# Repeated transposes of the identity ahead of TensorE's waits at stage boundaries

**Profiler page.** One profiled execution on the slowest core, in us unless ns is written; L12 is line 12 of the kernel. 1 busy time (PEld: TensorE's weight loads), 2 busy tenths in 40 slices (PEclk: granted clock), 3 DMA queues, 4 the chain that ended last, 5 costly groups with the idle time before them and its releaser, 6 DMA issues. The chain is left out here.

```text
span 1201.7 us, 16410 instructions
## 1 busy us (share of the span) xinstructions
PE 1039.8 (87%) x5483; PEld 872.5 (73%) x5483; DVE 736.9 (61%) x1148; ACT 709.5 (59%) x1219; POOL 229.9 (19%) x592
## 2 busy tenths in 40 slices
PE   7999997478999999975999754799999999946996
PEld 5899996367878788864878643578787787735884
DVE  6355555357676767745434376468888888825554
ACT  7566666257677777745332253367778777726654
POOL 3633432041212021000000054022123222110000
PEclk9999998679999999996999769799999999987998
DMA  8210100200000000008332288379999999929343
GB/s 284 92 32 27 32 10 10 63 1 1 1 1 19 1 17 0 19 17 283 135 129 105 88 322 306 127 238 386 386 377 397 376 391 382 380 53 350 123 148 115
DMA packets 80254, 186.94 MB, mean 156 GB/s; under 512 B 7182, under 2 KB 17433, under 8 KB 80194
## 3 DMA queue, kind: packets, MB, share of 16 engines
q1 hardware_dynamic: 74128, 169.30, 38.1%
q0 software_dynamic: 4608, 16.78, 5.5%
q10 hardware_dynamic: 1458, 0.11, 0.1%
HBM read 156.79 MB, written 31.47 MB: 157 GB/s over the span
## 5 line engine op out<-in xcount | busy, mean ns | idle before, releaser
L2103 DVE TENSOR_TENSOR ex_w_lo<-ex_raw,ex_w_hi 128x2048 fp32r<-128x2048 f32 x90 | 202.6, 2289 | 52.7 <-ACT ex_w_hi L2051 52.7
L2051 ACT ACTIVATE ex_w_hi<-ex_raw 128x2048 fp32r<-128x2048 f32 x90 | 167.9, 1908 | 13.3 <-PE ex_gp L1988 9.2
L1290 ACT ACTIVATE la_pt_hi<-la_turned 128x512 fp32r<-128x512 f32 x128 | 70.8, 596 | 48.8 <-PE la_turned L1172 47.8
L1426 DVE TENSOR_TENSOR la_pt_lo<-la_turned,la_pt_hi 128x512 fp32r<-128x512 f32 x128 | 82.4, 685 | 27.4 <-ACT la_pt_hi L1290 26.8
L1418 DVE TENSOR_REDUCE la_mx<-la_score 128x1 f32<-128x1024 f32 x64 | 77.7, 1214 | 3.9 <-PE la_score L1163 3.9
L1282 ACT ACTIVATE la_probs<-la_score,la_nm 128x1024 f32<-128x1024 f32 x64 | 71.6, 1119 | 8.1 <-DVE la_nm L1420 8.0
L1172 PE MATMUL la_turned<-ident,la_probs 128*128 128x128 f32 x512 | 69.8, 275 | 5.3 <-DVE la_qk_lo L1413 2.9
L1172 PEld LDWEIGHTS la_turned<-ident,la_probs 128*128 128x128 f32 x512 | 58.5, 142 | 17.3 <-DVE la_qk_lo L1413 6.4
L559 PE MATMUL mx_prod<-mx_w_hi,mx_xT_hi 128*128 128x512 f32 (+2 forms) x192 | 69.5, 362 | 0.1
L561 PE MATMUL mx_prod<-mx_w_hi,mx_xT_lo 128*128 128x512 f32 (+2 forms) x192 | 66.2, 345 | 0.0
L560 PE MATMUL mx_prod<-mx_w_lo,mx_xT_hi 128*128 128x512 f32 (+2 forms) x192 | 66.2, 345 | 0.0
(11 more groups left out here) (321 smaller groups left out, 2901.7 us busy)
## 6 DMA issues: line engine op xcount, KB each, us to landing
ex_raw<-in_w_e_gate_dram SPq DMA_DIRECT2D x32, 1024.0 KB, 13.3
ex_raw<-in_w_e_up_dram SPq DMA_DIRECT2D x32, 1024.0 KB, 13.2
ex_raw<-in_w_e_down_dram SPq DMA_DIRECT2D x32, 1024.0 KB, 12.7
mx_rows<-in_x_dram SPq DMA_DIRECT2D x8, 512.0 KB, 3.6
oq_rows<-y SPq DMA_DIRECT2D x8, 512.0 KB, 6.1
oq_w_raw<-in_w_out_dram SPq DMA_DIRECT2D x16, 256.0 KB, 8.5
op_res<-in_x_dram SPq DMA_DIRECT2D x8, 512.0 KB, 4.6
x_acc<-op_xo SPq DMA_DIRECT2D x8, 512.0 KB, 2.8
```

The source lines that it names most:

```text
L1290: act.activation(pt_hi[:, g % 2, 4 * b:4 * b + 4, j * P:(j + 1) * P], bank(u, b, last)[:, :].rearrange("p (k q) -> p k q", k=4), ACT.Copy) ...
L1426: dve.tensor_tensor(here(pt_lo), bank(u, b, last)[:, :].rearrange("p (k q) -> p k q", k=4), view32(here(pt_hi)), ALU.subtract).then_inc(lo ...
L2051: act.activation(w_hi[:, u, :], raw[:, u, :], ACT.Copy).then_inc(hi_ready[u], 1)
L2103: dve.tensor_tensor(w_lo[:, u, :], raw[:, u, :], view32(w_hi[:, u, :]), ALU.subtract).then_inc(lo_ready[u], 1)
```

**Starting point.**

- median of 3 runs: 1201.62 us (1201.33 to 1202.77)
- profiled execution, its time / its span: 1203.84 us / 1201.7 us
- TensorE busy (matmuls): 1039.8 us, 87%
- mean granted clock: 0.932

**Reference program.**

```python
h = rms_norm(x, norm_mix_g[i])
z = h @ w_in[i]                                  # 1024 x 1024 @ 1024 x 1184
ya = window_gqa(qa, ka, va, sink[i], rel_bias)   # 8 heads, +-128 tokens
yb = mla(c_q, c_kv, k_rope, positions, ...)      # 8 heads, all positions
y = jnp.concatenate([rms_norm(ya, g_out_a[i]), rms_norm(yb, g_out_b[i])], axis=-1)
x = x + y @ w_out[i]
h = rms_norm(x, norm_ffn_g[i])
x = x + ec_moe(h, w_router[i], w_e_gate[i], w_e_up[i], w_e_down[i])
gate = jax.nn.sigmoid(rms_norm(x, norm_ple_g[i]) @ w_ple_gate[i])
x = x + gate * (p[i] @ w_ple_proj[i])
return rms_norm(x, final_norm_g)
```

**Patch.** A helper issues n transposes of the identity matrix into a PSUM bank that nobody is using at that point; nothing reads what they write and they signal nothing. It is called at ten places of TensorE's program; the two in `project` run twice, in oq_ and in eg_, which makes 391 transposes.

```diff
+def spin(pe, bank, ident, n):
+    for _ in range(n):
+        pe.transpose(bank[:, 0:P], ident[:, :], ident[:, :])
...
@@ project (oq_ and eg_)
+            spin(pe, prod[0], ident, 60)
             transposes(0)
+            spin(pe, prod[0], ident, 16)
             for s in range(2, T + 5):
...
@@ mix_stage
+            spin(pe, score[1], ident, 16)
             pe.wait_ge(gain_in, 48)
...
@@ latent_attention
+            spin(pe, outp, ident, 8)
             latent_columns(0)
             latent_columns(1)
+            spin(pe, outp, ident, 45)
             pe.wait_ge(w_lo_ready, 3)
...
             rows_out(PAIRS - 1, NG - 1, PAIRS * T)
+            spin(pe, score[0], ident, 25)
...
@@ route_and_embed
             pe.matmul(revp[:, :, :], reverse[:, :], lists[:, :, SECOND:L], start=True, stop=True).then_inc(reversed_, 1)
+            spin(pe, colp, ident, 20)
...
@@ experts
+            spin(pe, gp, ident, 50)
             columns(0)
+            spin(pe, gp, ident, 15)
             gate(0, first=True)
...
             down(NE - 1, units=GATE, turn=NE)
+            spin(pe, gp, ident, 60)
```

**Forecast.** TensorE bounds most of the kernel but starts five stages at its lower clock: oq_ -2.0, ex_ -1.2, eg_ -0.3, first stage -0.8, la_ -0.3, about -4.6 us of 1201.6. Forecast 1197.0 us, 8 in 10 between 1193.0 and 1201.5.

**Outcome.** Change in run time: -0.49%.

| | before | after |
|---|---|---|
| median of 20 runs | 1203.40 us (1199.49 to 1209.98) | 1197.52 us (1190.94 to 1203.25) |
| ratio to before | | 0.9951, 95% interval 0.9935 to 0.9966 |
| profiled execution, its time / its span | 1203.84 / 1201.7 us | 1194.62 / 1192.5 us |
| mean granted clock of that execution | 0.932 | 0.960 |

The kernel became faster by 0.49%, or 5.9 us of 1203.4 (interval 4.1 to 7.8 us). The two profiled spans differ by 9.2 us, which is more than the medians do: single executions of one kernel are up to 12 us apart here, so one pair of traces says where time can go, and not how much goes there as a rule.

The account below looks back on a forecast made before the run.

Parts of the forecast that it names:

- oq_: Start of the output projection: eight transposes and fourteen slow matmuls run faster, no delay from sixty repeats; net -2.0 us.
- eg_: Start of the last gate: a fast TensorE wins some 0.7 us, overrun costs 1 to 1.5 us; entered as net -0.3 us.
- The main cause: At five stage starts TensorE begins at its lower clock level; repeats ahead of the wait raise it; net about -4.6 us.
- ex_: Start of the experts: faster transposes and ten slow matmuls, less 1 to 1.5 us delay; net -1.2 us, expected to last.
- mx_: First stage: matmuls follow at 0.43 us up to 15.3 us, though transfers and splits are nearly as slow; -0.8 us.
- la_: Latent attention: a gain of 0.3 us from the repeats.
- the prediction's own prices: At a stage start, about 0.9 us to win on eight transposes and 0.2 us for each slow matmul.
- The price: Overrun of repeats ahead of the wait: fifty in ex_ last 5.5 to 10.7 us against 5.6 us available; delay 1 to 1.5 us.
- The limit that was named: In eg_ VectorE has the fifth piece of w_lo only near 1097.2 us, so fast TensorE wins some 0.7 us, not 2.
- The overrun that was named: In eg_ sixty repeats last 6.6 to 12.8 us against 7.4 us available; 1 to 1.5 us delay.
- The other side: Repeats run slow, delaying eg_, ex_ and la_ by 5.4, 5.1 and 2.8 us: about 1211 us; over 0.2% slower, chance 0.08.

Follow-up runs that it names:

- run without the losses: Only ex_ repeats and 20 at the end of re_; against that kernel, 36 instead of 50, plus 24 before the second gate product; 0.9943 of before.

**Why the prediction was right.**

**The sum.** The prediction was 1197.0 us, 4.6 us under before, and measured were 1197.52 us and 5.9 us (ratio 0.9951, interval 0.9935 to 0.9966). The main cause is the one it named: at the starts of oq_ (output projection) and ex_ (experts) TensorE comes out of its wait at the upper clock level instead of the lower. In the profiled pair the granted clock from 540 to 550 us went from 0.50 to 0.83, and the first eight transposes of oq_ and of ex_ from 1.97 us to 1.09 and 1.04 us. With the repeats at these two places alone the kernel took 0.9966 of before (interval 0.9947 to 0.9985); with all the others alone, 250 repeats in mx_, la_, eg_ and at stage ends, 1.0001 (0.9983 to 1.0019). With only 12 and 8 repeats at the two places, over 7.2 and 3.8 us before the wait ended, the transposes took 1.97 us again and the ratio was 1.0002. So in ex_ what pays is that the clock is up at that moment. In oq_ about half of the gain has another source, told below, and the run with the few repeats lacked that one too.

**How it divides.** The terms were sized less well than their sum.

- oq_: forecast 2.0 us, measured 2.3 us with its repeats alone (ratio 0.9981, interval 0.9961 to 1.0002). Right in size, but only half for the reason given. In the traces 1.1 us are the faster transposes and product, the rest is that VectorE has the normalised rows ready 1.1 us sooner, which was not foreseen: a row of gains for which it had waited 2.5 to 3.3 us lands earlier. In all four traces with repeats there, and in none of the seven without, an instruction transfer falls into this stretch; whether it is the cause was not tested. The prediction's own working also leaves a gap: eight transposes and fourteen slow matmuls are 3.7 us by the prediction's own prices, of which it entered 2.0 without saying where the rest goes. A part of it goes into waits for pieces of the low weights, of 1.29 us in the middle of the first product.
- ex_: forecast 1.2 us, measured 3.6 and 4.2 us in two rounds with its repeats and the 20 at the end of re_ alone (0.9970 and 0.9965). This is the term that was mis-sized. Its own parts, 2.9 us won less 1 to 1.5 us of overrun, give 1.4 to 1.9 us and not 1.2. The price was near: the fifty repeats outlast the gather and the transposes came 0.15 to 2.7 us late in five traces, 1.5 us on average, where 1 to 1.5 us was forecast. What the prediction left out is the gate product of the second expert. It too starts behind a wait, of 3.3 us, behind which the clock can be low: in the five traces without repeats in ex_ it always had 7 or 8 slow matmuls, and in the five with the change's counts 12 or 13 in three and none in two. When there are none, the stretch from the landing of the gathered rows to the first transposes of the activations (ex_a) takes 24.5 and 25.8 us instead of 28.9, a gain of 3.0 to 4.3 us (from 28.86), and when there are twelve or more, 28.6 to 29.9, no gain of note. With 36 repeats instead of 50 and 24 more in the wait ahead of that second gate product both losses were gone, the stretch took 24.4 us, and the kernel took 0.9943 of before (0.9924 to 0.9961). Timed side by side, its median was 1.8 us under that of the kernel with the change's own counts in ex_.
- eg_ (the last gate): forecast 0.3 us, in the traces 0.6 us. The limit that was named holds: with TensorE at the upper level the first product runs into a wait of 1.1 us for the fifth piece of the low weights. The overrun that was named, 1 to 1.5 us, was 0.6, 1.1 and 2.0 us.
- mx_ (the first stage) and la_ (latent attention): forecast 0.8 and 0.3 us. In the three traces with repeats in mx_ the first product started at 10.4 to 10.8 us instead of 11.3 to 12.1, and the second at 18.2 to 19.1 us instead of 18.7 to 19.6, 0.5 us sooner on average; in the profiled pair the first one ran slow in its middle all the same and waited 0.58 us for a weight piece. In la_ nothing can be told apart: from TensorE's first instruction to the first scores it took 30.1 to 30.8 us with repeats and 29.3 to 31.1 without, and the first projection began 8.5 to 8.8 us behind that instruction instead of 8.2 to 8.6.

The timed run of these 250 repeats cannot judge the last two points: the forecasts for eg_, mx_ and la_ add up to 1.4 us, and its interval reaches from 2.0 us won to 2.3 us lost.

**What stays open.** The timed gain of ex_, 3.6 to 4.2 us, is more than the mean of its five traces, 1.3 us (28.86 less 27.57), and near that of the two traces with a fast second gate product, 3.7 us (28.86 less 25.18). It would agree if most timed executions are of that kind, but this was argued and not shown, and the profiled executions do not speak for it: the one with twelve or more slow matmuls took 1199.77 us where the median of its round was 1200.57, and the one with none took 1200.84 where the median was 1198.21. The shares do not add up either. oq_ alone and ex_ alone won 2.3 and 3.6 to 4.2 us, and the two starts together 4.1 us, not 5.9 to 6.5. That is within the intervals, but the run of both starts also lacked the 20 repeats at the end of re_, which both runs of ex_ alone had; its fifty repeats lasted 8.1 us, where they lasted 7.3 us in three traces out of four with those 20. What these 20 are worth was not timed alone. The run without the losses also won more (6.9 us, interval 4.7 to 9.1) than its trace shows in that stretch (4.4 us).

**The other side.** The repeats might have run slow throughout and delayed eg_, ex_ and la_ by 13 us. The short transposes did raise the clock: sixty of them took 6.7 to 9.5 us, not 12.8, and every group of fifty or sixty that began at the lower level ended at the upper.

**What to carry to other kernels.**

Filler work ahead of a wait pays where the work behind the wait is bound by TensorE, and little or nothing where it is bound by something else (pieces of weights in mx_, a chain of other engines in la_). Filler at the end of a stage was not tried by itself: 60 repeats at the end of ex_ left the clock low at the next stage's start, 6.3 us later, while 25 at the end of la_ had the next sixty begin slow in one trace and fast in another, 2.3 us later. A fixed number of repeats has no fixed duration: sixty lasted 6.7 us where the clock was up and 8.1 to 9.5 us where it was down, so the same number ended 3.2 us too early in one execution, in which the clock fell again, and up to 2.7 us too late in others. Prefer a count that ends shortly before the wait does, put the next few into the next wait instead, and look for short waits just behind the boundary too: here only the two of five traces in which the work behind the second one, of 3.3 us, ran fast gained anything in ex_, 3.0 and 4.3 us. One start was left alone by the change: the first product of re_ begins slow as well (705.70 to 711.24 us in the kernel before), and no run shows what repeats would win there.

**What was not expected of the hardware.**

The same wait does not always cost the clock. Behind an idle time of 3.3 us ahead of the second gate product of ex_, none, 7, 8, 12 or 13 matmuls were slow in the ten traces in which nothing fills that wait (none in two of them). The Trainium skill, in "TensorE: Matmul & The Clock Gate", section "Part 1: The HAM clock gate (the "warmup" mystery)", says that the chip's activity window runs freely and does not start with the kernel, so that the point of transition varies from run to run. By that, whether a wait costs anything depends on when it falls. The five traces with repeats in ex_ (none, none, 12, 13, 13) agree; the five without gave 7 or 8 every time, so there the count hardly varied.

Shorter waits are not safe either: in one trace of the kernel before, a wait of 2.31 us in oq_ was followed by matmuls 0.43 us apart, and in its second trace one of 1.52 us at the same place was not.

```profile
612.34 0.56 PE L328 MATMUL oq_prod<-oq_w_hi,oq_hT_hi 128*128 128x512 f32 x1 [2.31 <-DVE oq_hT_lo L266]
612.70 0.63 PE L329 MATMUL oq_prod<-oq_w_lo,oq_hT_hi 128*128 128x512 f32 x1
```

Single executions differ along with the clock. Among the twelve timed executions of the kernel before against itself, span and mean granted clock go together with a correlation of -0.87, and a line fitted through them gives 1.4 us more of span for each 0.001 less of clock. Among the 35, 18 and 26 executions of the kernel before that the other runs were timed beside, the correlation is -0.78 to -0.87 and the line gives 0.9 to 1.1 us. So one pair of traces can show 9.2 us for a change worth 5.9.

The record of the granted clock is not to be trusted at the start of a program: it read 1.00 from 0 to 20 us in the kernel before, while matmuls of 512 columns started 0.43 us apart up to 15.3 us.
